# Last stage of a hybrid attention/RWKV layer: token parts loaded in the scan, merge in four banks, output product by halves of the contraction

## What was changed

The tokens' own parts are loaded in the scan, into the place of slots that it has read by then; that leaves 7 of the raw buffers there, and an eighth is allocated in the last stage. The merge products of the second column half go to banks of their own. The output product runs over the first half of the contraction for both column halves and then over the second, so the two middle pieces of its weights change places. Transposes are issued in the middle of a piece or between two pieces, and the casts, subtractions and norms are reordered or halved to suit.

```diff
-            for n in range(HOMES):
-                sp.wait_ge(staged_b, 2 * HOME * (n + 1))
...
-                for j in range(4 * n, 4 * (n + 1)):
-                    sp.dma_start(k.homes[j], k.first_rows[2][j]).then_inc(k.rows_loaded, 16)
+            left(1)
+            for j in (0, 1, 2, 6):
+                load(k.homes[j], k.first_rows[2][j])
+            left(2)
+            for j in (3, 4, 5):
+                load(k.homes[j], k.first_rows[2][j])
+            for part in range(2):
+                load(k.own_parts[:, part].bitcast(F32), k.d_own[part, :, :, 1:CH + 1])
...
+    n = ROWS_GATES + ROWS_COLS
+    at = pieces_of[n][0]
+    pieces_of[n], pieces_of[n + 1] = (at, at + 2), (at + 1, at + 3)
+    pieces[at + 1], pieces[at + 2] = pieces[at + 2], pieces[at + 1]
...
-            for part, buf in enumerate((own_hi, own_lo)):
-                sp.dma_start(buf[:].bitcast(F32), k.d_own[part]).then_inc(own_loaded, 16)
             sp.dma_start(gate, k.d_bias_rows).then_inc(bias_loaded, 16)
-            for n in range(RAW, RAW + 4):
+            for n in range(HELD, HELD + 5):
                 load(n)
...
         def _(act):
...
+            split_hi(act, M0 + 1)
+            for j in range(2):
+                high(act, OUT + j)
+            turn_hi(0)
+            table_of_roots(act)
+            for j in range(2, 4):
+                high(act, OUT + j)
+            turn_hi(1)
+            split_hi(act, gu_at[0])
             for c in range(COLS2):
-                split_hi(act, M0 + c + 1)
-                turn_hi(c)
-            for c in range(COLS2):
-                split_hi(act, O0 + c + 1)
...
+                squares_of_half(act, 0, c)
+            root(act, 0)
...
                 split_hi(act, down_at[i])
                 if i + 2 < FF:
-                    split_hi(act, gu_at[i + 2])
+                    split_hi(act, gu_at[i + 2], slice(0, 1))
                 act.wait_ge(a_turned, i + 1)
...
                 act.copy(ah[:, i % 2], ps[:, 2 + i % 2, 0:H].rearrange("p (t q) -> p t q", q=P)).then_inc(a_hi, 1)
-            norm(1)
+                if i + 2 < FF:
+                    split_hi(act, gu_at[i + 2], slice(1, 2))
+            table_of_roots(act)
+            for c in range(COLS2):
+                squares_of_half(act, 1, c)
+            root(act, 1)
...
         def _(dve):
...
+            split_lo(dve, M0 + 1)
+            low(dve, OUT)
+            merged(0)
+            turn_lo(0)
+            low(dve, OUT + 1)
+            merged(1)
+            low(dve, OUT + 2)
+            turn_lo(1)
+            low(dve, OUT + 3)
             dve.wait_ge(rows_ready, 3)
...
+            out_half(0)
+            split_lo(dve, gu_at[0], slice(0, 1))
+            out_half(1)
             norm(0)
...
         def _(pe):
...
+            for c in range(COLS2):
+                outs = [ps[:, M_BANKS[c]], ps[:, M_BANKS[c] + 1]]
+                if c:
+                    pe.wait_ge(gated, GATES)
+                one_piece(M0 + c, 0, outs, of_heads)
+                one_piece(M0 + c, 1, outs, of_heads, (lambda: turn_merged(0)) if c else None)
+            pe.wait_ge(lo_turned, 1)
+            outs = [[ps[:, O_BANK + c]] * 2 for c in range(COLS2)]
+            one_piece(O0, 0, outs[0], turned_rows)
+            one_piece(O0 + 1, 0, outs[1], turned_rows, lambda: turn_merged(1))
+            pe.wait_ge(lo_turned, 2)
+            for c in range(COLS2):
+                one_piece(O0 + c, 1, outs[c], turned_rows)
+            turn_normed(0)
...
+            one_piece(gu_at[0], 0, outs, turned_rows, lambda: turn_normed(1))
+            pe.wait_ge(lo_turned, 4)
+            one_piece(gu_at[0], 1, outs, turned_rows)
             for i in range(FF):
                 if i + 1 < FF:
-                    inner(i + 1)
+                    inner(i + 1, lambda: turn_a(i))
+                else:
+                    turn_a(i)
                 pe.wait_ge(a_lo, i + 1)
```

More of the change, by code:

```diff
@@ L1731, in _, with left, load @@
         def _(sp):
-            for n in range(HOMES):
-                sp.wait_ge(staged_b, 2 * HOME * (n + 1))
+            def left(n):
+                sp.wait_ge(staged_b, 2 * HOME * n)
                 for p in PAIRS:
-                    sp.wait_ge(w_ready[p], HOME * (n + 1))
-                    sp.wait_ge(st_ready[p], HOME * (n + 1))
-                for j in range(4 * n, 4 * (n + 1)):
-                    sp.dma_start(k.homes[j], k.first_rows[2][j]).then_inc(k.rows_loaded, 16)
+                    sp.wait_ge(w_ready[p], HOME * n)
+                    sp.wait_ge(st_ready[p], HOME * n)
+            def load(home, piece):
+                sp.dma_start(home, piece).then_inc(k.rows_loaded, 16)
+            left(1)
[6 more added lines that the diff above has]
+                load(k.own_parts[:, part].bitcast(F32), k.d_own[part, :, :, 1:CH + 1])
             for p in PAIRS:
@@ L2154, in own_rows @@
     GATES, COLS2, M0, O0 = ROWS_GATES, ROWS_COLS, ROWS_GATES, ROWS_GATES + ROWS_COLS
-    RAW, RING = len(k.homes), 4
+    HELD, RING = len(k.homes), 4
+    RAW = HELD + 1
     (gu_at, down_at), pieces_of, pieces = k.first_rows
@@ L2159, in own_rows @@
     with Phase(nc, "own") as ph:
-        raw = k.homes
+        more = ph.sb("w_raw", [P, PK, BANK])
+        raw = k.homes + [more[:]]
         wh, wl = ph.sb("w_hi", [P, RING, PK, BANK], F32R), ph.sb("w_lo", [P, RING, PK, BANK], F32R)
-        own_hi, own_lo = ph.sb("own_hi", [P, KT, CH + 2], F32R), ph.sb("own_lo", [P, KT, CH + 2], F32R)
+        own_hi, own_lo = k.own_parts[:, 0], k.own_parts[:, 1]
         x = k.spare[2][:, 0:2]
@@ L2171, in own_rows @@
         m2 = m[:].rearrange("p (c n) -> p c n", n=BANK)
-        th, tl = own_hi[:, :, 0:P], own_lo[:, :, 0:P]
+        th, tl = own_hi, own_lo
         a = [k.spare_a[:, 2 * n:2 * n + 2] for n in range(2)]
@@ L2177, in own_rows @@
         ps = ph.psum(8)
-        T_BANK, Y_BANK = 4, 6
+        M_BANKS, O_BANK, T_BANK, Y_BANK = (2, 0), 2, 4, 6
         loaded = [ph.sem(f"w_loaded{s}") for s in range(RAW)]
-        own_loaded, bias_loaded, rows_loaded = ph.sems("own_loaded bias_loaded rows_loaded")
+        bias_loaded, rows_loaded = ph.sems("bias_loaded rows_loaded")
+        ALL_HELD = 16 * (HELD + 2)
         (hi_done, lo_done, used, rows_ready, gated, gate_done, m_ready, turned, hi_turned, lo_turned, x_step, sum_ready,
-         mean_ready, rstd_ready, h_ready, silu_ready, a_ready, a_turned, a_hi, a_lo, out_ready, step) = ph.sems(
+         mean_ready, rstd_ready, h_ready, silu_ready, a_ready, a_turned, a_hi, a_lo, y_ready, out_ready, step) = ph.sems(
             "w_hi_done w_lo_done piece_used rows_ready gated gate_done m_ready turned hi_turned lo_turned x_step sum_ready "
-            "mean_ready rstd_ready h_ready silu_ready a_ready a_turned a_hi a_lo out_ready dve_step")
+            "mean_ready rstd_ready h_ready silu_ready a_ready a_turned a_hi a_lo y_ready out_ready dve_step")
         block = ph.block()
@@ L2196, in load @@
             def load(n):
-                sp.wait_ge(lo_done, n - RAW + 1)
+                if n >= RAW:
+                    sp.wait_ge(lo_done, n - RAW + 1)
                 sp.dma_start(raw[n % RAW], pieces[n]).then_inc(loaded[n % RAW], 16)
-            for part, buf in enumerate((own_hi, own_lo)):
-                sp.dma_start(buf[:].bitcast(F32), k.d_own[part]).then_inc(own_loaded, 16)
             sp.dma_start(gate, k.d_bias_rows).then_inc(bias_loaded, 16)
-            for n in range(RAW, RAW + 4):
+            for n in range(HELD, HELD + 5):
                 load(n)
@@ L2209, in _ @@
                 sp.dma_start(row, k.d_gain_rows[:, r * D:(r + 1) * D].rearrange("p (c n) -> p c n", n=BANK)).then_inc(rows_loaded, 16)
-            for n in range(RAW + 4, N):
+            for n in range(HELD + 5, N):
                 load(n)
@@ L2224, in _, with split_hi, split_lo, high @@
             pool.tensor_tensor(mod("scale7"), mod("scale7"), gains[0], ALU.mult).then_inc(rows_ready, 1)
[L2226 to L2240, removed]
+        def split_hi(act, n, some=slice(None)):
+            for q in pieces_of[n][some] if n < CHUNKS else ():
+                high(act, q)
+        def split_lo(dve, n, some=slice(None)):
+            for q in pieces_of[n][some] if n < CHUNKS else ():
+                low(dve, q)
+        def high(act, q):
+            if q >= RING:
+                act.wait_ge(used, q - RING + 1)
+            if q < HELD:
+                act.wait_ge(k.rows_loaded, ALL_HELD)
+            else:
+                act.wait_ge(loaded[q % RAW], 16 * (q // RAW + (q % RAW == HELD)))
+            act.copy(wh[:, q % RING], raw[q % RAW]).then_inc(hi_done, 1)
+        def low(dve, q):
+            dve.wait_ge(hi_done, q + 1)
+            dve.tensor_tensor(wl[:, q % RING], raw[q % RAW], wh[:, q % RING].bitcast(F32), ALU.subtract).then_inc(lo_done, 1)
         def half(c):
             return slice(c * BANK, (c + 1) * BANK)
+        OUT = pieces_of[O0][0]
+        assert OUT == last(M0 + 1)
```

(107 more changed lines are left out.)

6 lines of the change are left out of this document (removed).

## What the kernel has to compute

```python
def merge_branches(p, o_na, o_rw, b_gate, p_na, p_rw, w_out):
    gates = jax.nn.sigmoid(p[..., OFF_GATE:] + b_gate)
    g_na, g_rw = jnp.split(gates, 2, axis=-1)
    return (g_na * (o_na @ p_na) + g_rw * (o_rw @ p_rw)) @ w_out
...
x = x + mod_x[5] * merge_branches(px, o_na, o_rw, b_gate[l], p_na[l], p_rw[l], w_out[l])
x = x + 0.5 * mod_x[8] * swiglu(modulated_norm(x, norm_ffn2[l], mod_x, 6), ffn2_wg[l], ffn2_wu[l], ffn2_wd[l])
return rmsnorm(x, norm_final)
```

## The kernel as it stood

| | |
|---|---|
| time, median of 3 runs | 2159.11 us (2153.31 to 2163.12) |
| profiled execution: own time, span of its slowest core (7) | 2155.06 us, 2153.3 us |
| spans of the 8 cores | 2131.6 to 2153.3 us |
| granted clock of the cores, mean, as a share of 2.4 GHz | 0.929 to 0.936 |
| busy share of the span: PE, DVE, ACT | 84%, 52%, 29% |
| last operation of the scan on DVE begins | 1934.42 us |
| first product of `own_rows` on PE begins | 1944.19 us |
| PE waits for the normed rows (L2332), both halves | 6.2 us |
| table load of ScalarE ahead of each square root (L2269) | 1.28 us |
| stretch 1940 to 1960: granted clock, DMA share, GB/s | 0.75, 0.98, 323 |

### One profiled run, no edit

How to read it: one execution, slowest core, us unless ns; L and a number is a source line. 1 busy time by engine, 2 the same in 40 slices (tenths; PEclk the granted TensorE clock), 3 DMA queues, 4 the chain that set the end, 5 groups by cost and what they waited for, 6 DMA issues and landing times. The chain is left out here.

```text
span 2153.3 us, 27118 instructions; the slowest of 8 cores (2131.6 to 2153.3 us)
## 1 busy us (share of the span) xinstructions
PE 1816.3 (84%) x11369; PEld 1512.6 (70%) x11369; DVE 1110.3 (52%) x1882; ACT 617.7 (29%) x912; POOL 134.2 (6%) x116
## 2 busy tenths in 40 slices
PE   4999999999999999999989879966148878766786
PEld 2588888887787888888777668863037777645565
DVE  4753443534434345345910236637966666636675
ACT  2621021121110211113421321135334444424464
POOL 0310000000000000000000000002512112101000
PEclk8999999999999999999999889968569999978899
DMA  8331131121312222210121230210000202009682
GB/s 286 119 118 59 59 108 59 69 88 60 108 59 69 88 74 93 79 40 20 40 89 39 69 108 20 94 73 0 0 1 2 80 2 80 7 2 329 213 301 74
DMA packets 58809, 176.39 MB, mean 82 GB/s; under 512 B 6176, under 2 KB 10048, under 8 KB 56256
## 3 DMA queue, kind: packets, MB, share of 16 engines
q1 hardware_dynamic: 58688, 174.66, 24.2%
HBM read 169.10 MB, written 5.54 MB: 81 GB/s over the span
## 5 line engine op out<-in xcount | busy, mean ns | idle before, releaser
L170 PE MATMUL ffn_ps<-h_lo,ffn_w_hi 128*128 128x512 f32 (+1 forms) x1184 | 419.1, 354 | 3.1 <-DVE ffn_w_lo L617 3.1
L171 PE MATMUL ffn_ps<-h_hi,ffn_w_lo 128*128 128x512 f32 (+1 forms) x1184 | 418.1, 353 | 0.0
L172 PE MATMUL ffn_ps<-h_hi,ffn_w_hi 128*128 128x512 f32 (+1 forms) x1184 | 417.7, 353 | 0.0
L170 PEld LDWEIGHTS ffn_ps<-h_lo,ffn_w_hi 128*128 128x128 f32 x1184 | 225.0, 190 | 34.4 <-DVE ffn_w_lo L617 3.4
L171 PEld LDWEIGHTS ffn_ps<-h_hi,ffn_w_lo 128*128 128x128 f32 x1184 | 225.0, 190 | 30.2 <-issue 0.2
L172 PEld LDWEIGHTS ffn_ps<-h_hi,ffn_w_hi 128*128 128x128 f32 x1184 | 224.7, 190 | 30.5
L747 DVE TENSOR_TENSOR ffn_a_whole<-ffn_a_whole,ffn_ps 128x512 f32<-128x512 f32 (+1 forms) x66 | 39.5, 599 | 351.3 <-PE ffn_ps L172 350.1
L760 DVE SCALAR_TENSOR_TENSOR first<-ffn_ps,gate,first 128x512 f32<-128x512 f32 (+1 forms) x264 | 170.6, 660 | 90.8 <-PE ffn_ps L172 90.7
L170 PE MATMUL ffn_ps<-ffn_a_lo,ffn_w_hi 128*128 128x512 f32 (+1 forms) x528 | 191.2, 362 | 21.8 <-DVE first L760 21.7
L171 PE MATMUL ffn_ps<-ffn_a_hi,ffn_w_lo 128*128 128x512 f32 (+1 forms) x528 | 189.8, 359 | 0.0
L172 PE MATMUL ffn_ps<-ffn_a_hi,ffn_w_hi 128*128 128x512 f32 (+1 forms) x528 | 189.3, 358 | 0.0
(11 more groups left out here) (391 smaller groups left out, 3201.7 us busy)
## 6 DMA issues: line engine op xcount, KB each, us to landing
ffn_raw<-in_w_ffn_dram SPq DMA_DIRECT2D x66, 512.0 KB, 5.0
ffn_squares<-in_w_ada_late_dram SPq DMA_DIRECT2D x32, 512.0 KB, 4.2
row<-in_w_ada_late_dram SPq DMA_DIRECT2D x32, 512.0 KB, 4.0
ada_ada_w<-in_w_ada_dram SPq DMA_DIRECT2D x6, 2048.0 KB, 18.4
projection_raw<-in_w_rw_dram SPq DMA_DIRECT2D x15, 512.0 KB, 4.8
alpha<-in_w_gu_dram SPq DMA_DIRECT2D x6, 1024.0 KB, 7.1
beta<-in_w_gu_dram SPq DMA_DIRECT2D x6, 1024.0 KB, 7.1
first<-in_w_gu_dram SPq DMA_DIRECT2D x5, 1024.0 KB, 7.2
```

What stands on the lines that cost most here:

```text
L170: pe.matmul(out, whi, alo, start=start, stop=False)
L171: pe.matmul(out, wlo, ahi, start=False, stop=False)
L172: return pe.matmul(out, whi, ahi, start=False, stop=stop)
```

## Forecast, written ahead of the run

The last stage was taken as a chain from ScalarE over VectorE to TensorE with no engine full. Five terms summed to 32 us, less 3 for DMA, giving 2130 us, range 2117 to 2145.

## On the chip

New time over old: 0.987, so faster.

The changed kernel takes 2130.53 us in the median of four executions (the kernel before in the same runs 2157.28 us). This median counts one execution of 2273.97 us, in which the cores of one die ran at a mean clock of 0.82 to 0.83; the other three have a median of 2125.94 us, and the ratio, taken without it, is 0.987, with a 95% interval of 0.984 to 0.990, so about 28 us less.

What follows compares the result with a forecast made beforehand.

Steps and rivals of the forecast that it cites:

- earlier start: Start of the last stage: PE's wait for the tokens' parts, 18.4 us, shrinks; PE starts some 3.5 us sooner.
- merged rows and output product: PE's 10.9 us wait for merged rows: the second half's product and output pieces' splits fill it, gaining 7 us.
- first norm and start of the SwiGLU: Squares by halves, a 1.28 us table load off the chain and an earlier first transpose gain 3 us.
- steps: SwiGLU steps: transposes between the pieces remove the wait for the activations' low part, 1.65 us in ten steps, 16 us.
- end: End of the last stage: last product and norm by halves and the second table load gain 2.5 us.
- three microseconds off for DMA: Last stage: 3 us deducted because a step wants 330 GB/s, above 323 moved, so loaded pieces may run out.
- strongest way to no gain: Last 80 us: a denser PE granted clock 0.75 instead of 1.00 takes 27 us longer, giving 2157 us.

## Review

### Why the prediction held, and which terms of it were off

**The main cause.** The time fell by about 28 us because the last stage, from the first cast of a weight in `own_rows` to the end of a core's span, became 32.5 us shorter (214.8 to 182.3 us, medians of the 8 cores; 214.4 to 217.7 on the cores before, 181.2 to 183.8 after). Of these, 18.5 to 19.7 us are one thing: in a SwiGLU step the cast and the subtraction of the activations no longer stand behind a cast (1.9 us) and a subtraction (2.3 us) of a weight that is needed much later, and their transposes are done between two pieces of the next product. With this new order alone in the kernel before, the stage took 195.4 us and the time was 2137.4 against 2157.7 us; with it alone taken out of the changed kernel, the stage took 202.0 us on cores with a full clock.

**The sum was right, in part by luck.** The prediction added up five terms to 32 us, and the stage gained 32.5. Term by term, forecast and measured: earlier start 3.5 and 2.8, merged rows and output product 7 and 7.2, first norm and start of the SwiGLU 3 and 1.2, steps 16 and 18.5, end 2.5 and 2.8. The errors cancel. That the forecast of 2130 us lies within 1 us of the median is chance, as three of the four executions of the changed kernel lie at 2122, 2126 and 2135 us.

**It takes both edits, and the order of casts is the one that opens the way.** The prediction named the right queue, a cast and a subtraction ahead of the activations' own, but gave the gain to the place of the transposes ("with the transposes between the pieces this wait goes"). With the old order of casts and the new place of the transposes a step took 10.42 us, as long as with both old (10.40). With the new order of casts and the old place it took 9.61, and with both new 8.41. So the place alone gives nothing, the order alone 0.8 us a step, and the place 1.2 more once the order is new. The reason is a cycle through the ring of four split pieces. The second cast of a chunk can begin only when the piece four before it is used. After it come its subtraction and the low part, and then 24 products until the next such point: 1.93, 2.29, 0.42 and 5.6 us, with the hand-overs about 10.4. The new order takes the activations out of that cycle. The place of the transposes then hides what is left, a wait of 10.8 us in 11 steps.

**The term for the steps was too small.** It said 1.65 us a step in ten steps, 16 us, from the wait for the low part. Measured were 2.09 us in a whole step (10.50 to 8.41), and 18.5 us over the ten steps between the first low part and the last, since the first gained 4.4 us and the last took 6.8 us instead of 4.3. The wait alone is not the whole, for two reasons. The 8.85 us of busy PE hold the tail of the last product before the wait (a product lasts 0.39 us in the trace, but the next starts 0.23 after it) and a first product after it that is followed 0.34 us later. And the products themselves come a little closer together: on all eight cores 0.232 us apart in the steps of the kernel before, and still so with only the step order changed, but 0.227 to 0.228 in the changed kernel. Over 36 products that is 0.17 us, the whole difference between a step of 8.58 us with only the step order changed and one of 8.41. Which of the other edits does this was not tested.

**Loading the tokens' parts early: right in kind.** The prediction gave 3.5 us. PE now starts 4.37 us after the first cast, before 5.7 to 8.6; the gate sums are ready 2.8 us sooner. With that load alone put back, the low part of the eleventh step came 2.9 us later. The stage took 4.4 us more, but the rest of that is the clock of the last products on five cores, which kernels without the late load show too.

**The merged rows and the output product: right in sum, by luck in its parts.** Seven us were forecast from the fourth gate sum to the new x, and 7.2 were measured. But the first merged half gained nothing (49.6 and 49.5 us), although all ahead of it was 2.8 us sooner. VectorE was to do the subtraction of the first output weight ahead of the merge, and the cast of that weight waited 1.9 us for its load:

```profile
1994.16 1.91 ACT L2260 CAST own_w_hi<-alpha 128x2048 fp32r<-128x2048 f32 x1 [1.92 <-DMA alpha<-in_w_out_dram]
```

The prediction let the splits of the output pieces "fill these waits" and missed this new wait. With the merge put ahead of that subtraction, the merged half came at 45.9 us and the stage took 179.3 us. All the gain of that term came behind the first merged half: 3.7 us up to the second one and 6.2 us in the output product. Some 1.4 of these 6.2 are the clock, by an estimate from the trace: before, about eight products there came 0.43 us apart behind a wait of PE, in the changed kernel about one, and each costs 0.2 us. The stretch of 6 us at the start of the output product, core 7 before (granted clock 0.52) and core 6 after (1.00):

```profile
1999.00:2005.00 6.00, 4.63 (x11) 3.70 (x12) 4.20 (x3) 4.19 (x3) 0.00 (x0) 0.52 0.59 218
2008.00:2014.00 6.00, 5.99 (x29) 4.64 (x28) 4.95 (x3) 4.18 (x4) 0.00 (x0) 1.00 1.00 316
```

**The first norm and the start of the SwiGLU: too large, and the gain there was the step order's.** Three us were forecast, 1.2 came. The norm itself gained 1.3 (5.6 to 4.3 us). From the norm to the first low part it took about 20 us before and after. But with only the step order changed that stretch took 17.7 us, so the other edits cost over 2 us in it, and with the norm's 1.3 taken off about 1 us in all. The first product of the SwiGLU is now cut in two by the second transpose. VectorE does the low part of these transposed rows (L2346) ahead of the second weight's subtraction, stands idle for 4.49 us before it, and PE then waits 1.76 us for that subtraction (core 6):

```profile
2029.29 0.69 DVE L2346 TENSOR_TENSOR own_parts<-own_ps,own_parts 128x512 fp32r<-128x512 f32 x1 [4.49 <-ACT own_parts L2295]
2029.90 2.28 DVE L2264 TENSOR_TENSOR own_w_lo<-alpha,own_w_hi 128x2048 fp32r<-128x2048 f32 x1
2032.32 0.47 PE L170 MATMUL own_ps<-own_w_lo,own_parts 128*128 128x512 f32 x1 [1.76 <-DVE own_w_lo L2264]
```

No run moved that subtraction, so how much of the 2 us it holds is not shown.

**The end.** 2.5 us were forecast, 2.8 came (12.7 to 9.9 us). The table load of the square root, 1.28 us, now starts at 2121.88 us on core 6, ahead of the last products at 2123.44. In the kernel before it stood between the last sum of squares and the square root. The Trainium skill, page "ScalarE: Activation LUTs", section "What ACT_TABLE_LOAD costs", puts it at 1283 ns plus a drain of 1380 ns. The trace of the kernel before agrees with the first figure (1.28 us at 2016.57) and shows the square root at 2017.86, with no such drain behind it.

**The three microseconds off for DMA were wrong in their reason.** The prediction expected the stock of loaded pieces to shrink, since a step of 8.9 us wants 330 GB/s. The demand is higher than that: three pieces of 1.05 MB in 8.41 us are 374 GB/s. Steps ran at 315 and 331 GB/s with the queues full (shares of 1.02 and 1.03), and the stock did shrink: near the end ScalarE waited three times for a weight, 1.9 us together. But PE had no wait in the steps except for the low part, twice, 3.4 us in all, and none of it was a load. That the profiled execution fell by 20 us and not by 32.5 is due to where its slowest core entered the stage: at 1952.1 us, 15 later than the slowest entry before, after a stretch at a clock of 0.81 from 90 to 251 us, where both kernels are alike. The stretch from the start of the scan to the first cast of the stage, which now holds two loads more, took 358.4 us in both.

**The strongest way to no gain was the clock** (0.75 over the last 80 us, 2157 us). After the change all 8 cores had 1.00 from 2060 to 2100 us, so it didn't come about here.

### What to carry to other kernels

Where two engines prepare operands for a third in program order, write down for each small operation that the third waits for which long ones stand ahead of it and what those wait for in turn; here a 0.4 us cast moved ahead of a 1.9 us one, with its transposes moved forward too, gave over half of the whole gain, and the second move gave nothing without the first. The same reading finds the loss: an operation put early to fill a wait takes its own wait with it, here that for a weight's load. When the slowest core is decided far ahead of the change, measure the changed stage by itself on all cores.

### What the runs showed of the hardware

**A third level of the clock, that of some cores only.** In whole SwiGLU stretches (2060 to 2100 us) the granted clock was 0.81 on cores 0 to 3 of the kernel with the old step order, and on cores 4 and 5 of the one with the transposes behind. The others had 1.00 in the same execution. Products came every 0.26 us instead of 0.23, and the stage took 6 to 13 us longer. Cores 6 and 7 of the changed kernel had 0.81 from 90 to 251 us, while the other two of their die did not. The Trainium skill, page "TensorE: Matmul & The Clock Gate", Part 1, tells of a peak-current limiter that takes a die to 13/16 of the clock, 0.8125, once three of its cores run dense products. The value agrees. The reach does not quite: in two of the three cases only two of the four cores of a die had it, and the denser changed kernel (PE busy 8.40 of 8.40 us) had 1.00 on all eight cores in that stretch. What sets it off is open.

**The last products may start at the lower of the two main levels.** Ahead of them PE waits 1.99 us, on every core of the changed kernel and of three variants of it. With the tokens' parts loaded late they then began 0.43 us apart on five cores of eight, at a mean clock of 0.62 on core 0; in the changed kernel 0.23 apart at 1.00 on all eight. This is 1.6 us of the end. With the first merge moved ahead of a subtraction it was five cores too, and with the old order of casts seven, so it needs no late load (first core 0 with the late load, then core 0 after):

```profile
2099.50:2104.00 4.50, 4.42 (x12) 3.34 (x12) 1.41 (x3) 0.05 (x2) 0.00 (x0) 0.62 0.00 0
```

```profile
2106.00:2111.00 5.00, 3.06 (x12) 2.17 (x12) 3.06 (x6) 1.10 (x5) 0.00 (x0) 1.00 0.00 0
```

**GpSimd stretches a subtraction of VectorE.** In the kernel before, one subtraction took 4.42 us beside a GpSimd operation of 2.52 us that began 0.25 us ahead of it, where others take 2.29; the difference, 2.1 us, is about the rest of that operation. The timeline of DVE and then of POOL (GpSimd), before:

```profile
1978.85 2.64 DVE L2239 TENSOR_TENSOR own_w_lo<-beta,own_w_hi 128x2048 fp32r<-128x2048 f32 x1 [2.57 <-ACT own_w_hi L2234]
1981.41 4.42 DVE L2239 TENSOR_TENSOR own_w_lo<-v_tok_first,own_w_hi 128x2048 fp32r<-128x2048 f32 x1
...
1978.31 2.77 POOL L2222 TENSOR_SCALAR beta<-beta 128x1024 f32<-128x1024 f32 x1
1981.16 2.52 POOL L2224 TENSOR_TENSOR first<-first,alpha 128x1024 f32<-128x1024 f32 x1
```

The Trainium skill, page "SBUF — State Buffer", section "Who interferes with whom", says that a VectorE instruction with two SBUF inputs contends with a GpSimd instruction that reads SBUF, and calls the port pair that they share an exclusive lock. The row of 4.42 us agrees. The one before it does so less: it ran beside a GpSimd operation of 2.77 us that began 0.54 us ahead of it, and took only 2.64 us. No run took the GpSimd operations away, so what they cost the stage wasn't measured.
